# A second mixer whose input products are made in three fp32r passes, with its four groups written out

## What was changed

In the dt stage x is stored to a tensor in DRAM, h is split into a high part (which takes x's place in SBUF) and a low part (in place of earlier scratch). Each group now has ten pieces: six for conv and four for z. The weights of a piece are split by ScalarE and VectorE, its product takes three fp32r passes, and a z piece goes through Silu in transposed form and is then transposed like the conv pieces. The chunks hold no z product. The diagonal products move to banks 1 and 2, where z was; the transposed y goes through the same banks (but for the last chunk of a group, which keeps 5 and 4), and the output products have 6 and 7 to themselves and come after the diagonal products of the next chunk. The decay rows are loaded four heads at a time. x is loaded back tile by tile to be updated and stored again, and in the last group it is brought back whole, and ScalarE sums its squares there for the norm that follows. The loop over groups is written out for every engine.

```diff
+            hhi = nc.alloc_sbuf_tensor_at("ssm_h_high", [P, KD, SEQ], f32r, offset=x_base)[:, :, :]
+            hlo, _ = place("ssm_h_low", LO, (KD, SEQ), f32r)
+            assert at <= LO
+            parked, h_hi = sem("x_parked"), sem("h_high")
+            parked_t = x_parked.rearrange("(t p) d -> p t d", p=P)
...
+                    sp.dma_start(parked_t, x[:, :, :]).then_inc(parked, 16)
...
+                    act.wait_ge(parked, 16)
+                    for k in range(KD):
+                        nc.scalar.copy(hhi[:, k], hT[:, k]).then_inc(h_hi, 1)
...
+                    for k in range(KD):
+                        dve.wait_ge(h_hi, k + 1)
+                        v.tensor_tensor(hlo[:, k], hT[:, k], hhi[:, k].bitcast(f32), ALU.subtract)
...
-            gT, g_bank = (gT0, gT1), (5, 4)
+            gT, g_bank = (gT0, gT1), [(1, 2)] * (NCH - 1) + [(5, 4)]
...
+                    def load_rbc(g, c):
+                        nh = HPG // 2
+                        for i in range(2):
+                            sp.wait_ge(diff, (g * NCH + c + 1) * NBAT - (NBAT // 2) * (1 - i))
+                            sp.dma_start(rbc[:, i * nh:(i + 1) * nh], acs_rows[bass.ds(g * HPG + i * nh, nh), c * CHUNK:(c + 1) * CHUNK].unsqueeze(0).to_broadcast([P, nh, CHUNK])).then_inc(rb_loaded[i], 16)
...
+                    def load_tile(g, t):
+                        sp.wait_ge(x_stored[t % 2], (g * (NT // 2) + t // 2) * 16 + 16)
+                        sp.dma_start(xr[:, t % 2], x_parked[t * P:(t + 1) * P, :]).then_inc(x_in[t % 2], 16)
+                    def store_tile(g, t):
+                        sp.wait_ge(o_out, (g * CPG + t + 1) * 2)
+                        sp.dma_start(x_parked[t * P:(t + 1) * P, :], xr[:, t % 2]).then_inc(x_stored[t % 2], 16)
...
                             for k in range(KD):
-                                last = nc.tensor.matmul(ps[:, (c % 2) * 2 + h], w[:, k], hT[:, k, h * HALF:(h + 1) * HALF], start=(k == 0), stop=(k == KD - 1))
-                        last.then_inc(xw_used, 1)
+                                n_ = slice(h * HALF, (h + 1) * HALF)
+                                last = three_passes(ps[:, s_ * 2 + h], wh[s_][:, k], wl[s_][:, k], hhi[:, k, n_], hlo[:, k, n_], k == 0, k == KD - 1)
+                        last.then_inc(w_used, 1)
...
-                        def z_product(c, a):
-                            t = c * TPC + a
-                            if t == 0:
-                                pe.wait_ge(w_z, g * 16 + 16)
-                                pe.wait_ge(raw_out, g * CTG + CTG)
-                            if t >= TPC:
-                                pe.wait_ge(z_out, g * CPG + t - TPC + 1)
-                            for k in range(KD):
-                                if k == KD - 2 and c and a == TPC - 1:
-                                    for a_ in range(TPC):
-                                        out_turn(c - 1, a_)
-                                last = nc.tensor.matmul(ps[:, 1 + a], hT[:, k, t * P:(t + 1) * P], zw[:, k], start=(k == 0), stop=(k == KD - 1))
-                            last.then_inc(z_used, 1)
...
+                        for c in range(1, NPC):
+                            piece_product(g, c)
+                            if c - 1 in TURNS:
+                                piece_turn(c - 1)
+                        piece_turn(NPC - 1)
...
                         for c in range(NCH):
+                            cb_product(c)
                             if c:
-                                cb_product(c)
-                            z_product(c, 0)
-                            if c == 0:
-                                cb_product(c)
-                            z_product(c, 1)
-                            if c:
-                                for a in range(TPC):
-                                    out_product(c - 1, a)
-                            if c:
                                 pe.wait_ge(st_out, g * (NCH - 1) + c)
                                 for a in range(TPC):
                                     t = c * TPC + a
                                     last = nc.tensor.matmul(ps[:, 3 + a], CTt[:, t * P:(t + 1) * P], state, start=True, stop=True)
                                 last.then_inc(yo_done, 1)
+                                for a in range(TPC):
+                                    out_turn(c - 1, a)
...
+                                pe.wait_ge(g_out, g * CPG + c * TPC)
                             for b in range(NBAT):
                                 pe.wait_ge(mt_ready, (g * NCH + c) * NBAT + b + 1)
                                 for hh in range(HB):
                                     hd = b * HB + hh
                                     cols = slice(hd * DH, (hd + 1) * DH)
                                     m = mt[b][:, hh]
-                                    nc.tensor.matmul(ps[:, 6, cols], m[:, 0:P], xdt[:, 0, cols], start=True, stop=True)
-                                    nc.tensor.matmul(ps[:, 7, cols], m[:, P:2 * P], xdt[:, 0, cols], start=True, stop=False)
-                                    last = nc.tensor.matmul(ps[:, 7, cols], m[:, 2 * P:3 * P], xdt[:, 1, cols], start=False, stop=True)
+                                    nc.tensor.matmul(ps[:, 1, cols], m[:, 0:P], xdt[:, 0, cols], start=True, stop=True)
+                                    nc.tensor.matmul(ps[:, 2, cols], m[:, P:2 * P], xdt[:, 0, cols], start=True, stop=False)
+                                    last = nc.tensor.matmul(ps[:, 2, cols], m[:, 2 * P:3 * P], xdt[:, 1, cols], start=False, stop=True)
...
+                            if c:
+                                for a in range(TPC):
+                                    out_product(c - 1, a)
                         for a in range(TPC):
                             out_turn(NCH - 1, a)
+                        if more:
+                            pe.wait_ge(cb_out, (g + 1) * NCH)
+                            piece_product(g + 1, 0)
                         for a in range(TPC):
                             out_product(NCH - 1, a)
-                        pe.wait_ge(o_read, (g + 1) * 2 * CPG)
-                    conv_product(0, 0)
-                    with pe.Fori(0, SSM_G - 1) as g:
-                        group(g, True)
-                    group(SSM_G - 1, False)
...
                             for b in range(NBAT):
+                                if b % 2 == 0:
+                                    pool.wait_ge(rb_loaded[b // 2], (g * NCH + c) * 16 + 16)
...
+                        nc.scalar.copy(wh[s_], wr[s_]).then_inc(w_hi, 1)
...
+                                nc.scalar.activation(inner[c % 2], both_, ACT.Silu).then_inc(raw_out, 1)
...
+                        if not more:
+                            junk = zs[:, 0:2].rearrange("p a n -> p (a n)")
+                            for t in range(NT):
+                                act.wait_ge(o_out, (g * CPG + t + 1) * 2)
+                                act.wait_ge(x_sq if t else rt_done, t if t else (g + 1) * CPG)
+                                nc.scalar.activation(junk, x[:, t], ACT.Square, accum_out=small[:, t:t + 1]).then_inc(x_sq, 1)
...
+                        v.tensor_tensor(wl[c % 2], wr[c % 2], wh[c % 2].bitcast(f32), ALU.subtract).then_inc(w_lo, 1)
...
+                            if c > 1:
+                                out_add(c - 2, 1, (0,))
...
+                                if c > 1 and b == 0:
+                                    out_add(c - 2, 1, (1,))
...
-                norm_phase(layer, 1, True, squared=layer == 0)
+                norm_phase(layer, 1, True, squared=True)
...
```

More of the change, by code:

```diff
@@ L1796, in ssm_phase @@
             NBAT = HPG // HB
+            NPC = CTG + GT
+            TURNS = [c for c in range(NPC) if c != GT + 1]
+            NTU = len(TURNS)
+            ALL = WORK + HTW
             at = base
[L1798 to L1801, removed]
-            cv_at = at
-            cv, at = view(at, (2, SEQ))
-            BT, at = view(at, (SEQ,))
-            CTt, at = view(at, (SEQ,))
@@ L1817, in ssm_phase @@
[L1817 to L1823, removed]
-            gT, g_bank = (gT0, gT1), (5, 4)
+            xr, at = view(at, (2, D))
+            tq, at = view(at, (GW,))
+            cbt, at = view(at, (LC,))
+            assert at <= LO
+            at = LO + KD * SEQ
+            BT, at = view(at, (SEQ,), ALL)
@@ new lines, in ssm_phase @@
+            CTt, at = view(at, (SEQ,), ALL)
+            xs, at = view(at, (NT, GW), ALL)
+            Btok, at = view(at, (NT, P), ALL)
+            zs, at = view(at, (NT, GW), ALL)
+            state, at = view(at, (GW,), ALL)
+            ow_at = at
+            ow, at = view(at, (GT, D), ALL)
+            wh1, p_at = place("piece1_high", ow_at, (KD, P), f32r)
+            wl1, p_at = place("piece1_low", p_at, (KD, P), f32r)
+            wr1, at = view(at, (KD, P), ALL)
+            wr0, at = view(at, (KD, P), ALL)
```

(149 more changed lines are left out.)

135 lines of the change are left out of this document (60 added, 75 removed).

## The computation

```python
def _mamba2_mixer(h, w_in, conv_w, conv_b, dt_bias, a_log, d_skip, norm_g, w_out):
    proj = h @ w_in
    z, xbc, dt = jnp.split(proj, [SSM_INNER, SSM_INNER + SSM_CONV_DIM], axis=-1)
    xbc = jax.nn.silu(_causal_depthwise_conv(xbc, conv_w, conv_b)).astype(jnp.float32)
    xs, bm, cm = jnp.split(xbc, [SSM_INNER, SSM_INNER + SSM_GROUPS * SSM_STATE], axis=-1)
    ...
    y = (y + xs * d_skip.astype(jnp.float32)[:, None]).reshape(bsz, s, SSM_INNER)
    g = (y * jax.nn.silu(z.astype(jnp.float32))).reshape(bsz, s, SSM_GROUPS, SSM_INNER // SSM_GROUPS)
    g = g * lax.rsqrt(jnp.mean(g * g, axis=-1, keepdims=True) + NORM_EPS)
    g = g.reshape(bsz, s, SSM_INNER) * norm_g.astype(jnp.float32)
    return g.astype(h.dtype) @ w_out

def _ssd_chunked(x, a, bm, cm):      # chunks of 256 tokens, 4 groups of 8 heads
    a_cs = jnp.cumsum(a, axis=-1)
    decay = jnp.exp(_segsum(a))
    cb = jnp.einsum('clgn,csgn->gcls', cm, bm)
    y_diag = jnp.einsum('gcls,gecls,csgep->clgep', cb, decay, x)
    ...
    y_off = jnp.einsum('clgn,cgepn,gecl->clgep', cm, states, jnp.exp(a_cs))
```

## The kernel as it stood

| what | value |
|---|---|
| time, median of 3 runs | 3140.39 us (3140.23 to 3143.47) |
| profiled execution, its own time | 3132.95 us |
| its span | 3131.2 us |
| mean granted clock of TensorE | 0.928 |
| TensorE busy in the span | 2594.7 us (83%) |
| VectorE busy | 1728.5 us (55%) |
| ScalarE busy | 1183.3 us (38%) |
| GpSimd busy | 945.0 us (30%) |

### One profiled run, no edit

One profiled execution on the slowest core, in us unless ns is written; L12 is line 12 of the kernel. 1 busy time (PEld: TensorE's weight loads), 2 busy tenths in 40 slices (PEclk: granted clock), 3 DMA queues, 4 the chain that ended last, 5 costly groups with the idle time before them and its releaser, 6 DMA issues. The chain is left out here.

```text
span 3131.2 us, 39247 instructions
## 1 busy us (share of the span) xinstructions
PE 2594.7 (83%) x12942; PEld 1877.8 (60%) x12943; DVE 1728.5 (55%) x1877; ACT 1183.3 (38%) x1546; POOL 945.0 (30%) x736
## 2 busy tenths in 40 slices
PE   2599838889589889946999999999999859988872
PEld 1379726657378788835455445445455448887772
DVE  6488865545575665552345345345345453556676
ACT  0421133341365554532134144144133333555663
POOL 0132059963032222230044044044035001232333
PEclk9899969999699999965999999999999879999996
DMA  9411013350475666550211211111111043557676
GB/s 396 152 40 44 10 37 107 119 178 30 175 281 209 239 263 241 201 215 19 93 27 54 67 27 54 47 39 50 55 37 27 34 179 137 214 197 298 262 291 226
DMA packets 96046, 420.66 MB, mean 134 GB/s; under 512 B 10560, under 2 KB 27456, under 8 KB 67808
## 3 DMA queue, kind: packets, MB, share of 16 engines
q1 hardware_dynamic: 77088, 343.17, 30.4%
q0 software_dynamic: 18880, 76.55, 6.8%
HBM read 379.19 MB, written 48.89 MB: 137 GB/s over the span
## 5 line engine op out<-in xcount | busy, mean ns | idle before, releaser
L194 PE MATMUL ps<-w_low,x_high 128*128 128x256 f32 x1504 | 439.2, 292 | 18.9 <-DVE x_low L835 17.9
L195 PE MATMUL ps<-w_high,x_low 128*128 128x256 f32 x1504 | 429.2, 285 | 0.0
L196 PE MATMUL ps<-w_high,x_high 128*128 128x256 f32 x1504 | 428.7, 285 | 0.0
L825 DVE TENSOR_TENSOR w_low<-w_raw,w_high 128x2048 fp32r<-128x2048 f32 x160 | 407.8, 2576 | 26.0 <-ACT w_high L771 24.3
L771 ACT CAST w_high<-w_raw 128x2048 fp32r<-128x2048 f32 x184 | 347.9, 1907 | 128.5 <-DMA w_raw<-in_experts 127.6
L1879 PE MATMUL ps<-work 128*128 128x512 f32 x768 | 335.5, 595 | 13.0 <-DMA work<-in_ssm_xbc 9.4
L2018 POOL TENSOR_SCALAR work<-work,small 128x256 f32<-128x256 f32 x128 | 167.2, 1306 | 496.9 <-DMA work<-acs_rows 264.3
L194 PEld LDWEIGHTS ps<-w_low,x_high 128*128 128x128 f32 x1504 | 291.8, 194 | 36.7 <-issue 31.4
L195 PEld LDWEIGHTS ps<-w_high,x_low 128*128 128x128 f32 x1504 | 292.2, 194 | 0.4
L196 PEld LDWEIGHTS ps<-w_high,x_high 128*128 128x128 f32 x1504 | 292.0, 194 | 0.0
L1879 PEld LDWEIGHTS ps<-work 128*128 128x128 f32 x768 | 144.8, 191 | 189.4 <-issue 179.6
(11 more groups left out here) (401 smaller groups left out, 5202.4 us busy)
## 6 DMA issues: line engine op xcount, KB each, us to landing
w_raw<-in_experts SPq DMA_DIRECT2D x192, 1024.0 KB, 6.1
work<-in_ada_w SPq DMA_DIRECT2D x6, 4096.0 KB, 18.8
work<-in_ada_w SPq DMA_DIRECT2D x96, 256.0 KB, 2.7
yrows<-work POOLq DMA_DIRECT2D x47, 512.0 KB, 3.0
work<-acs_rows SPq DMA_DIRECT2D x16, 1024.0 KB, 8.6
work<-in_ssm_xbc SPq DMA_DIRECT2D x24, 512.0 KB, 3.6
work<-in_hy_in SPq DMA_DIRECT2D x10, 1024.0 KB, 4.8
hrows<-work SPq DMA_DIRECT2D x4, 2048.0 KB, 6.9
```

The lines of the kernel that those rows point to most:

```text
L194: nc.tensor.matmul(out_, lh, rl, start=start, stop=False)
L195: nc.tensor.matmul(out_, ll, rh, start=False, stop=False)
L196: return nc.tensor.matmul(out_, lh, rh, start=False, stop=stop)
L825: nc.vector.tensor_tensor(wlo[:, q], raw[:, slot[q]], whi[:, q].bitcast(f32), ALU.subtract).then_inc(lo_done, 1)
```

## Expected

The order of TensorE's instructions was taken to bound the kernel in the second mixer. Sum: 92 - 30 - 3 + 6 = 65 us less, predicted 3075 us, range 3040 to 3125 us, chance of faster 0.88.

## Measured

Run time stayed within half a per cent, down by 0.37%.

The kernel after took 3127.69 us (median of 17 runs, 3121.3 to 3136.88), the kernel before 3137.86 us beside it. The ratio is 0.9963 with a 95% interval of 0.9955 to 0.9972: faster by 0.4%, about 11 us, where 65 us had been forecast. The profiled execution after took 3121.95 us, with a span of 3120.3 us; before it was 3132.95 and 3131.2 us, so the two traces differ by 10.9 us, as the medians do, and can be set against each other. Each of them is 5 to 6 us under its own median.

What follows compares the result with a forecast made beforehand.

Steps and rivals of the forecast that it cites:

- TensorE's work, 92 us less: Second mixer: fp32r passes replacing fp32 conv and z products save 109 us, transposing z adds 17 us; 92 us less.
- Waits in the chunks, 30 us: Mixer chunks: without z products filling TensorE, each loses 1 to 3 us waiting for other engines, some 30 us in all.
- splitting the weights: Pieces of the mixer: the added work on ScalarE and VectorE fits under a piece of 11 us.
- The start, 3 us later: Start of the mixer's pieces: the first piece comes some 3 us later.
- ScalarE's 29 us of waiting: Dt stage: parking x and splitting h fit under the 29 us for which ScalarE waits there.
- The squares, 6 us saved: Norm behind the mixer: it saves about 6 us of squares.
- The rival: Chunks become chains of engines in turn, 30 us and more instead of 23; 3160 us; chance of slower 0.08.
- One figure of the prediction: Second mixer: 750 us hold some 12.7 chunks, so per chunk GpSimd needs 17 us and VectorE 27 us.

## Looking back

### Why the prediction was right in its direction and wrong in its size

**The main cause.** The kernel lost most of its gain because the z products had kept TensorE at work while each chunk's chain ran on the other engines. Without them TensorE waited 70 us in the mixer's main block instead of 36 us, and behind those waits it ran at half its clock: the mean granted clock fell from 0.98 to 0.93, and the state and diagonal products, which are the same before and after, took 43 us longer. The runs that show it: 66 products that nobody reads, 57 us of work, put where TensorE waited, made the kernel 28 us faster (3099.7 against 3127.7 us) and brought the clock back to 0.98; the same products put where it did not wait made it 52 us slower (3180.0 us).

**TensorE's work, 92 us less: right.** It was reckoned as 109 us from three fp32r passes of 0.23 us in place of one fp32 product of 0.87 us, less 17 us for the transpositions of z. A piece took 11.0 us instead of 13.7 us, all piece and z products 444.5 us instead of 553.2 us, and the transpositions 15 us more.

**Waits in the chunks, 30 us: wrong in what a wait costs.** The step that failed is "I expect the chunks to lose 1 to 3 us each to such waits, some 30 us in all". It priced a wait as the time in it alone, and the sum had no term for the clock. The state product behind a wait of 2.8 us took 3.8 instead of 1.9 us in group 1, and the 24 diagonal products behind it 10.1 instead of 5.3 us. In three of the four groups such a stretch of 10 us came in chunk 0 or 1. In chunk 3, behind a wait of 1.9 us, chunk and output products together took 29.5 instead of 24.5 us. The 43 us of slower work are the largest part of the miss. The granted clock of 0.98 had been read as a constant of the block; it went with TensorE's waiting little.

**The size of the waits: near by luck.** The block's waits grew by 34 us, but those in the chunks by 17 us only, from 29 to 46 us. Another 16 us came among the pieces, which the prediction had put at nothing, as splitting the weights was to fit under a piece of 11 us: that held within a group, but at the start of each of the three later groups TensorE waited 2.8 us for the split weights of the second piece and 1.4 to 3.6 us ahead of its first transposition.

**The start, 3 us later: wrong, 10.7 us.** That the store of x and the split of h would fit under ScalarE's 29 us of waiting was right; ScalarE began the split 12 us into the stage. But the store of 4 MB was issued ahead of the 128 KB of dt weights on the same queue, and these landed after 11.8 us instead of 2.0 us, so that TensorE's first product waited for 13.6 us instead of 3.3 us. Another 2 us came ahead of the first piece, whose weights are now split, and this execution reached the stage 1.7 us sooner. With the two DMAs in the other order the products followed the issue after 2.3 us. The Trainium skill's "DMA: Bandwidth & Descriptors", in "Queues, rings and completion order", says that each DMA engine consumes the descriptors of a ring in order; by that rule the small load waits for the large store in front of it, as it did here.

**The last group: missing from the sum.** It brings back all of x, 4 MB, in front of the decay rows of chunk 1, and GpSimd got them 20 us after they were asked for. With the rows issued ahead of the output weights and of x, the last group took 258.4 us instead of 269.1 us. These 11 us are part of the waits and of the slow work above, not a further term.

**The squares, 6 us saved: right.** All that follows the block is 6.8 us shorter.

**The rival**, chunks of 30 us in which the engines take turns, came out for a part of them: chunks 0 and 1 together took 34.9 to 43.5 us, for some 20 us of TensorE's work at its full clock (two transpositions of pieces 1.8, two C B products 1.3, diagonal products twice 5.3, two state products and the off-diagonal one 1.7 each, transposition of y 0.9 us), while chunk 2 took 24.5 us and lost nothing. It did not outweigh the shorter pieces.

Added up, 92 - 34 - 43 - 10.7 + 6.8 = 11 us, the measured difference; as the 43 us were first found as the remainder of the busy time, this sum had to close, and what supports it is that the state and diagonal products alone show the same 43 us. With the clock held up by the unread products, the decay rows issued first and the dt weights issued ahead of the store, the kernel took 3069.2 us, close to the 3075 us forecast; that is chance, as this kernel has 57 us of work that the forecast did not know and lacks costs that it did not know either. One figure of the prediction was misread: 750 us hold some 12.1 chunks and not 12.7, so VectorE needed 28 us and GpSimd 18 us per chunk; nothing else rests on it.

Not settled is which single instruction of the chain holds chunks 0 and 1 longest. In the one run that moved a z piece behind chunk 0, GpSimd's decays were ready 15 us early and nothing was gained, so there it was the gating, the norm and the transposition of y; in the order of the change the two ends lie close: in group 0 the diagonal products of chunk 1 began at 1642.7 us, ScalarE took the last exponential that they need at 1646.2 us. Not settled either is why the clock fell in chunk 0 of one group and in chunk 1 of the others.

### What to carry to other kernels

Before work is taken out of TensorE's stream, ask what it was hiding: independent products between the links of a chain can be worth their own time in waits, and more in clock. Price a wait of 2 to 3 us on TensorE at what follows it too, since the next products may run at half speed, and read the granted clock by stretch and not as a mean. When a change adds a large transfer, look at every small load that is issued right behind it on the same queue, in the first and in the last turn of a loop as well as in the middle.

### What the runs showed of the hardware that was not expected

- Waits of 1.9 to 3.6 us, none of them long, went with a clock that fell behind them for up to 10 us, but the same wait of 2.8 us in chunk 0 was followed by slow diagonal products in one group of four. With 57 us of unread products in the waits, TensorE waited 35 us less and its other work was 53 us shorter.
- At the start of the block one fp32r pass of 512 columns started 0.43 us after another, and 0.227 us once the clock had risen. The Trainium skill's "TensorE: Matmul & The Clock Gate", in "Wait — 56ns, not 53.3ns?", has 426.7 ns and 215.7 ns for start to start at 512 columns; the trace agrees with the first, and is 5% above the second.
- A load of 128 KB took 11.8 us to land behind a store of 4 MB, and 2.2 us ahead of it.
